# First norm by token halves, first tile pair multiplied plainly, squares added on VectorE

## The edit

The constants come in two transfers, the small ones (c, eps, pick) first, then the layer's parameters, then the rest. ScalarE squares the tiles of x, VectorE adds the squares up, and one pass of TensorE with the matrix of ones (two matmuls) sums over the partitions. The root and the reciprocal are taken by halves of 320 tokens, and the normalised tiles are made for all channels of the first half, then of the second. In layer 1 the modulation and the first half's reciprocal belong to the end of layer 0. The first pair (hv0, hx0) is multiplied plainly, with eight products, the first token half ahead of the second; T3 is built after h, T1, T2 and T4 after the sine arguments of the filters, for pair 1. The second filter product moves behind the first four products of pair 1, and the later filter products by half a pair. Waits of pair 0 elsewhere move to pair 1.

```diff
 LEVELS = [1, 2, 4, 8, 16, 32, 64]
 UNITS = 2 * NT
 MASKED_LEVELS = LEVELS[1:5]
-for _n, _w in ([("ident", 128), ("ones", 128), ("bones", 128), ("rot", 128), ("cos", 512), ("sin", 512),
-                ("feat", T), ("mfwd", 256), ("mbwd", 256), ("eps", 4), ("c", 256), ("pick", 4)]
+for _n, _w in ([("c", 256), ("eps", 4), ("pick", 4), ("ident", 128), ("ones", 128), ("bones", 128), ("rot", 128), ("cos", 512), ("sin", 512),
...
 
+        rstd, sq_sum = u_x
...
+            n_c = CCOL["ident"][0]
+            pool.dma_start(cst[:, 0:n_c], A["cst"][:, 0:n_c]).then_inc(c_in, 16)
+            pool.dma_start(par[:, :], A["par"][bass.ds(0, 1), :, :].rearrange("a p n -> (a p) n")).then_inc(par_in, 16)
+            pool.dma_start(cst[:, n_c:NCONST], A["cst"][:, n_c:NCONST]).then_inc(consts_in, 16)
             for l in range(DEPTH):
...
                     cols = slice(4 * T * i, 4 * T * (i + 1))
                     pool.dma_start(x[:, cols], A["x" if l == 0 else "y"][:, cols]).then_inc(x_back[i], 16)
                 if l < DEPTH - 1:
+                    pool.wait_ge(merged_ready, KD)
+                    pool.dma_start(par[:, :], A["par"][bass.ds(l + 1, 1), :, :].rearrange("a p n -> (a p) n")).then_inc(par_in, 16)
                     for k in range(KD):
                         pool.wait_ge(out_read, k + 1)
...
-            pe.wait_ge(consts_in, 16)
+            pe.wait_ge(c_in, 16)
             pe.wait_ge(sc_done, 1)
-            def sum_of_squares(k):
-                return wide_mm(1, ones, u_v[k % 2], k == 0, k == KD - 1)
...
                     rows_of_mod(0, q, ringslot(i))
-                    if n in (1, 2):
-                        k = 4 * n - 4 + q
-                        pe.wait_ge(sq_ready, k + 1)
-                        sum_of_squares(k).then_inc(sq_used if k < KD - 1 else sums_ready, 1)
+                if n == 2:
+                    pe.wait_ge(consts_in, 16)
+                    pe.wait_ge(sq_used, KD - 1)
+                    wide_mm(1, ones, sq_sum).then_inc(sums_ready, 1)
                 if n >= 1:
                     turn_row(mod_bank[:, 8 * (n - 1):8 * n], modrow[(n - 1) % 2]).then_inc(row_turned, 1)
...
+                def first_pair():
+
+                    pe.wait_ge(filt_copied, 1)
+                    hv, hx = weights("z", PAIRS[0][0]), weights("z", PAIRS[0][1])
+                    for part in range(2):
+                        for k in range(KD):
+                            pe.wait_ge(h_ready, KD * part + k + 1)
+                            right = ht(k)[:, HALF * part:HALF * (part + 1)]
+                            for m, w in enumerate((hv, hx)):
+                                i = mm(half_bank(2 * part + m), w[:, k * 128:(k + 1) * 128], right, k == 0, k == KD - 1)
+                                if part == 0 and k == 0 and m == 0:
+                                    i.then_inc(w_used, 1)
+                                if k == KD - 1 or (part == 1 and k == 3 and m == 1):
+                                    i.then_inc(z_prod, 1)
+                    pe.wait_ge(z_prod, 5)
+                    pe.sem_inc(w_used, 2)
+
...
-                        if n == 0:
-                            pe.wait_ge(t_ready, 2 * k + 2)
+                        if n == 1:
+                            pe.wait_ge(t_ready, 5 + k)
                         i = mm(half_bank(2), S1[:, k * 128:(k + 1) * 128], T1(k), k == 0, k == 3)
                     i.then_inc(z_prod, 1)
 
...
-                product5(0)
-                product6(0)
-                last_three(0)
-
+                first_pair()
+                first_four(1)
                 pe.wait_ge(hid_ready, 1)
                 wide_mm(6, fw[64:128, 0:64], hid[64:128, :], rows=slice(0, 64)).then_inc(hid_full, 1)
-                first_four(1)
                 last_three(1)
+                first_four(2)
                 pe.wait_ge(hid_ready, 2)
                 filters(0)
                 filters(1)
-                first_four(2)
+                last_three(2)
                 filters(2)
                 filters(3)
-                last_three(2)
                 first_four(3)
                 filters(4)
                 last_three(3)
...
-                        pe.wait_ge(sq_ready, KD + j)
-                        sum_of_squares(j - 1).then_inc(sq_used, 1)
                 if l < DEPTH - 1:
                     pe.wait_ge(mod_row, 8)
                     turn_row(mod_bank[:, 24:32], modrow[1]).then_inc(mods_ready, 1)
-                    pe.wait_ge(sq_ready, 2 * KD)
-                    sum_of_squares(KD - 1).then_inc(sums_ready, 1)
                     pe.wait_ge(sq_used, 2 * KD - 2)
+                    wide_mm(1, ones, sq_sum).then_inc(sums_ready, 1)
                 pe.sem_inc(layer_over, 1)
 
 
...
 
 
             def pre_square(k):
                 if k >= 2:
-                    act.wait_ge(sq_used, k - 1)
+                    act.wait_ge(sq_used, max(1, k - 2))
                 A_(u_v[k % 2], xt(k), ACT.Square).then_inc(sq_ready, 1)
+
+            def roots(n):
+
+                act.wait_ge(sums_ready, n + 1)
+                for part in range(2):
+                    A_(rstd[:, HALF * part:HALF * (part + 1)], ps[:, 512 + HALF * part:512 + HALF * (part + 1)], ACT.Sqrt,
+                       scale=1.0 / D, bias=eps(EPS_NORM)).then_inc(rt_ready, 1)
 
             def pre_copy_row(n):
                 act.wait_ge(w_used, 4 * n + 4)
...
 
             pre_copy_row(0)
             act.wait_ge(x_in, 16)
-            for k in range(KD - 2):
+            for k in range(KD):
                 pre_square(k)
             pre_copy_row(1)
-            pre_square(KD - 2)
-            pre_square(KD - 1)
             pre_copy_row(2)
+            roots(0)
             pre_copy_row(3)
             for l in range(DEPTH):
                 step.again()
                 act.wait_ge(x_ready, l + 1)
-                act.wait_ge(sums_ready, l + 1)
-                A_(u_x[0], wide(1), ACT.Sqrt, scale=1.0 / D, bias=eps(EPS_NORM)).then_inc(rt_ready, 1)
                 act.wait_ge(par_in, l * 16 + 16)
 
                 n_root = [0]
...
                     act.wait_ge(xn_ready, k + 1)
-                    for s, (lo, hi) in enumerate(((0, S), (S, T))):
+                    A_(ht(k)[:, 0:HALF], tA[2 + k % 2][:, 0:HALF], ACT.Identity, scale=dcol("A", 2 * k), bias=dcol("B", 2 * k)).then_inc(h_ready, 1)
+                for k in range(KD):
+                    act.wait_ge(xn_ready, KD + k + 1)
+                    for s, (lo, hi) in enumerate(((HALF, S), (S, T))):
                         i = A_(ht(k)[:, lo:hi], tA[2 + k % 2][:, lo:hi], ACT.Identity, scale=dcol("A", 2 * k + s), bias=dcol("B", 2 * k + s))
                         if s == 0:
                             i.then_inc(step.next(), 1)
...
+                for m, (o, b, after) in enumerate(((0, 0, 1), (T, 1, 2), (HALF, 2, 4), (T + HALF, 3, 5))):
+                    act.wait_ge(z_prod, after)
+                    A_(z[:, o:o + HALF], half_bank(b), ACT.Copy).then_inc(z_copied, 1)
+                act.wait_ge(z_copied, 4)
+                act.sem_inc(z_added, 3)
+                sine(0)
                 for j in range(JT):
-                    copied(j, 1)
-                    copied(j, 5)
-                    copied(j, 6)
-                    if j < 2:
-                        sine(j)
+                    if j:
+                        copied(j, 1)
+                        if j == 2:
+                            sine(1)
+                        copied(j, 5)
+                        copied(j, 6)
                     if j >= 2:
 
...
                 act.sem_inc(layer_over, 1)
 
 
...
             dve.sem_inc(x_ready, 1)
+
+            def square_added(k, before):
+
+                dve.wait_ge(sq_ready, (KD if before else 0) + k + 1)
+                if k > 1:
+                    dve.wait_ge(sq_used, before + k - 1)
+                TTn(sq_sum, u_v[0] if k == 1 else sq_sum, u_v[k % 2], ADD).then_inc(sq_used, 1)
+
+            mod = dcol("mod", 0, 48)
+            m3 = mod.rearrange("p (a n) -> p a n", n=2)
+
+            def modulation(n):
+
+                dve.wait_ge(par_in, n * 16 + 16)
+                dve.wait_ge(mods_ready, n + 1)
+                TTn(m3[:, 0:16, :], mod_bank.rearrange("p (a n) -> p a n", n=2), pcol("bada", 0, 16).unsqueeze(2).to_broadcast([128, 16, 2]), ADD).then_inc(step.next(), 1)
+                step.settle()
+                V.tensor_copy(dcol("B", 0, 16), dcol("mod", 0, 16)).then_inc(step.next(), 1)
+                STT(dcol("A", 0, 16).rearrange("p (a n) -> p a n", n=2), m3[:, 8:16, :], 1.0, pcol("g", 0, 8).unsqueeze(2).to_broadcast([128, 8, 2]), ADD, MUL).then_inc(step.next(), 1)
+                step.settle()
+
+            def root_inverted(part, value):
+
+                cols = rstd[:, HALF * part:HALF * (part + 1)]
+                dve.wait_ge(rt_ready, value)
+                V.reciprocal(cols, cols).then_inc(step.next(), 1)
+                step.settle()
+
```

(124 more changed lines are left out.)

5 lines of the change are left out of this document (removed).

## The program it belongs to

```python
def _rmsnorm(x, g, eps=1e-6):
    return x * lax.rsqrt(jnp.mean(x * x, axis=-1, keepdims=True) + eps) * g

def _layer(x, cvec, p, lam_init, ctx):
    mod = jax.nn.silu(cvec) @ p["w_ada"] + p["b_ada"]
    shift, scale, gate = jnp.split(mod, 3, axis=-1)
    h = _rmsnorm(x, p["norm_g"]) * (1.0 + scale[:, None, :]) + shift[:, None, :]
    z = h @ p["w_in"]        # split: Hyena, RWKV-7, attention, gates
    ...
    out = merged @ p["w_out"]
    return x + gate[:, None, :] * out
```

## The kernel as it stood

| what | value |
|---|---|
| device time, median | 2750.89 us |
| profiled execution, its own time / its span | 2752.66 us / 2750.9 us |
| busy: TensorE, VectorE, ScalarE, GpSimd | 92%, 44%, 29%, 21% |
| granted TensorE clock, mean | 0.963 |
| x landed, first square begins | 18.89 us |
| last of the 16 modulation weight tiles awaited until | 41.45 us |
| DMA engines busy, from about 2 to 24 us | 90% or more in nearly every slice |
| first normalised tile begins, layer 0 / layer 1 | 50.42 / 1414.44 us |
| end of the first pair, layer 0 / layer 1 | 83.1 / 1446.25 us |

### One profiled run, no edit

One profiled execution on the slowest core, in us unless ns is written; L12 is line 12 of the kernel. 1 busy time (PEld: TensorE's weight loads), 2 busy tenths in 40 slices (PEclk: granted clock), 3 DMA queues, 4 the chain that ended last, 5 costly groups with the idle time before them and its releaser, 6 DMA issues. The chain is left out here.

```text
span 2750.9 us, 58600 instructions
## 1 busy us (share of the span) xinstructions
PE 2527.5 (92%) x25144; PEld 1699.7 (62%) x25144; DVE 1204.0 (44%) x2168; ACT 799.4 (29%) x1514; POOL 564.5 (21%) x505
## 2 busy tenths in 40 slices
PE   5989997899899999999979999978998989999999
PEld 2547664566676767666545576645766666666665
DVE  3763426463736373221147534264645464632111
ACT  3221424443434342101022214155333333320110
POOL 1223220122222221111022322202131313121110
PEclk9999998999999999999999999999999999999999
DMA  6111121010101010321531121301010101012131
GB/s 260 46 44 60 62 84 46 24 34 27 35 27 35 27 35 28 107 69 63 191 136 54 35 69 50 126 1 39 25 37 24 39 19 42 20 69 81 61 107 69
DMA packets 41944, 165.64 MB, mean 60 GB/s; under 512 B 5184, under 2 KB 5184, under 8 KB 40160
## 3 DMA queue, kind: packets, MB, share of 16 engines
q1 hardware_dynamic: 35856, 131.09, 14.2%
q0 software_dynamic: 5840, 30.87, 2.9%
HBM read 149.88 MB, written 12.06 MB: 59 GB/s over the span
## 5 line engine op out<-in xcount | busy, mean ns | idle before, releaser
L729 PE MATMUL ps<-scr 32*32 32x32 f32 (+9 forms) x17704 | 679.6, 228 | 90.3 <-issue 31.7
L729 PEld LDWEIGHTS ps<-scr 32*32 32x32 f32 (+5 forms) x17704 | 523.4, 123 | 287.0 <-issue 232.3
L783 PE MATMUL ps<-x,ring 128*128 128x320 f32 x1184 | 363.7, 449 | 25.7 <-DVE scr L2051 22.6
L729 PE MATMUL ps<-h,ring 128*128 128x320 f32 x1184 | 366.6, 452 | 21.1 <-ACT h L1638 17.8
L783 PEld LDWEIGHTS ps<-x,ring 128*128 128x128 f32 x1184 | 225.8, 196 | 125.9 <-issue 46.2
L729 PEld LDWEIGHTS ps<-h,ring 128*128 128x128 f32 x1184 | 225.3, 197 | 122.9 <-issue 32.3
L2051 DVE TENSOR_TENSOR scr<-ps,scr 128x320 f32<-128x320 f32 x174 | 84.3, 490 | 445.8 <-PE ps L729 277.8
L587 POOL TENSOR_TENSOR ring<-ring,sums 128x512 f32<-128x512 f32 x66 | 90.7, 1374 | 763.0 <-PE ps L729 674.9
L1587 ACT ACTIVATE scr<-ps 128x320 f32<-128x320 f32 x174 | 75.5, 435 | 388.3 <-PE ps L729 289.7
L729 PE MATMUL ps<-h,sums 128*128 128x320 f32 x592 | 175.8, 437 | 0.2
L783 PE MATMUL ps<-h,ring 128*128 128x320 f32 x592 | 175.9, 438 | 0.0
(11 more groups left out here) (281 smaller groups left out, 2960.2 us busy)
## 6 DMA issues: line engine op xcount, KB each, us to landing
ring<-in_w SPq DMA_DIRECT2D x240, 512.0 KB, 3.5
spill<-x POOLq DMA_DIRECT2D x8, 640.0 KB, 3.3
scr<-spill POOLq DMA_DIRECT2D x2, 2560.0 KB, 9.6
x<-in_x SPq DMA_DIRECT2D x1, 2560.0 KB, 16.3
yc<-in_win POOLq DMA_DIRECT2D x2, 1280.0 KB, 8.7
x<-in_x POOLq DMA_DIRECT2D x2, 1280.0 KB, 7.8
out_y<-x POOLq DMA_DIRECT2D x8, 320.0 KB, 6.5
x<-out_y POOLq DMA_DIRECT2D x2, 1280.0 KB, 8.1
```

Source lines behind the costliest of these rows:

```text
L729: return nc.tensor.matmul(out, lhsT, rhs, start=start, stop=stop)
L783: return nc.tensor.matmul(out, lhsT, rhs, start=False, stop=stop, skip_group_check=True)
```

## Measured

New time over old: 0.9892, so faster.

The changed kernel takes 2722.06 us, the median of four runs (2716.82 to 2730.42), against 2751.69 us before: a ratio of 0.9892 with a 95% interval of 0.986 to 0.9923. That is 29.6 us faster; the forecast was 41, and its range of 2698 to 2724 holds the median, by 1.9 us: two of the four runs, 2724.21 and 2730.42, lie above it. The profiled execution, 2716.82 us, is the fastest of the four; its span is 2715.0 us.

The account below looks back on a forecast made before the run. TensorE bounds the kernel (92% busy) but waits where the change acts. Start 10, boundary 11 and first pairs 22 sum to 43, less a few for VectorE's queue: about 41 us, giving 2710 us, range 2698 to 2724.

Parts of the forecast that it names:

- The first pair: First tile pair, both layers: eight plain products take 21 us instead of 31.8; gain 11 us each, 22 in all.
- VectorE's longer queue: Before pair 1: differences are built behind the plain pair, pair 1 may wait a microsecond or so; a few us off 43.
- The boundary: Between the layers: seven of eight sums leave a full TensorE, 8 us; shorter reciprocal and modulation chain, 3 us.
- The start: First layer: split constants, sums off TensorE and reciprocal beside last weights start the first normalised tile near 40 us; gain 10.
- its way to the other side: VectorE holding up pairs 1 to 3 and a fresh wait for first weight tiles eat the gain: 2755 us; slower 0.02.

## Review

### Why the prediction held, and which of its terms did not

**The main cause.** The gain comes from the first tile pair being multiplied plainly, with the differences and the small filter products moved for it (these moves were not run without it). The kernel before with that alone took 2738.93 us against 2760.15, a ratio of 0.9914 (0.9887 to 0.994); the whole change on the same chip took 2735.57, 0.9912. The change without it took 2750.54 against 2753.76 on another chip, 0.9996 (0.9984 to 1.0009). Seven products are fewer than eight, but before the first pair could end TensorE stood idle. In layer 1 of the kernel before it waited 7.9 us between the first and the last of them: 1.6 for h, 0.33 for VectorE's differences, 0.62 for a copy of ScalarE and 5.34 for an addition of VectorE. Its last product then ran at the lower clock level, 4.61 us in place of 2.32. The addition waited for its turn and not for its data, as the timeline before shows: the product that it adds ended at 1434.15, and VectorE came to the additions (L2051) at 1440.61, behind the sine arguments of the filters (L2020 to L2026).

```profile
1430.33 0.81 PE L783 MATMUL ps<-x,sums 128*128 128x320 f32 x2 [0.33 <-DVE x L2083]
1431.76 2.39 PE L783 MATMUL ps<-x,ring 128*128 128x320 f32 x8 [0.62 <-ACT scr L1587]
...
1435.48 0.95 DVE L2020 TENSOR_SCALAR scr<-ps,par 64x640 f32<-64x640 f32 x1
...
1440.09 0.49 DVE L2026 TENSOR_SCALAR scr<-scr 64x640 f32<-64x640 f32 x1
1440.61 1.28 DVE L2051 TENSOR_TENSOR scr<-ps,scr 128x320 f32<-128x320 f32 x3
```

The plain pair needs only h, with nothing to add up, and the differences are built beside it. Not tried was the other way out: seven products with these additions ahead of the sine arguments. As an estimate from the same rows, that could save up to 5.34 + 2.29 = 7.6 us in layer 1, where the plain pair saved 9.1. So the runs show that the plain pair carries the gain, and not that the gain needs it.

**The first pair, forecast 11 us in each layer: nearly right.** From the first normalised tile to the end of the last product it fell from 32.7 to 22.0 us in layer 0 and from 31.8 to 22.7 in layer 1, 10.7 and 9.1 us; the forecast had 21 us for the plain pair. In a second trace it took 25.9 us in layer 0, with a wait for a weight tile, and 22.5 in layer 1. The trace of the kernel before shows a granted clock of 0.50, the lower level of 1.2 GHz, over the late last product of layer 1 (1441.6 to 1446.3 us), after the wait for VectorE. The Trainium skill, "TensorE: Matmul & The Clock Gate", section "What's actually happening", calls the throttled state the default that activity releases; the trace agrees, with 0.50 behind the wait and 1.00 from 1452.4 to 1454.8 us, and by that rule a wait costs more than its length.

**VectorE's longer queue, forecast to cost a few us (43 less 2): right in kind, 8.6 in size, and mostly given back.** From the end of the first pair to the first transpose of the taps' product, which follows pair 3, it took 56.2 and 56.9 us before and 60.6 and 61.2 after, 4.3 us more in each layer, with waits of 0.75 to 2.42 us for VectorE's additions. The transposes and transforms behind them took 4.2 us less in layer 0 and 3.0 in layer 1 (24.9 to 20.7 and 23.7 to 20.7 us), a gain that the forecast had no term for. There a wait for ScalarE among the transposes fell from 2.13 to 1.0 us, and the first 16 matmuls of the transforms took 7.13 us in place of 10.09 and 8.83; in layer 0 the granted clock over them was 0.70 before and 1.00 after. The kernel with the plain pair alone shows the same 20.8 and 20.7 us, the change without it 23.7 and 23.6.

**The boundary, forecast 11 us (8 for seven sums of squares taken off TensorE, 3 for a shorter chain behind them): 9.0 in the trace.** The stretch of the additions into x fell from 78.1 to 71.6 us with the sums on VectorE, 6.5 in place of 8. Between its first and its last addition only six sums stood, and the place of the seventh went to VectorE's own last sum: from the last addition to TensorE's last pass with the ones it is 3.07 us before and 3.08 after. From the last addition to the first normalised tile it fell from 11.4 to 8.9, 2.5 in place of 3. The forecast's own terms for these 3 us come to 2.0 (2.1 for half of the reciprocal and 0.7 for the modulation, less 0.8 for an addition). It left out ScalarE's table load of 1.28 us, which stood between the sums and the root before (at 1407.50) and is done ahead of the last pass now (at 1380.48).

**The start, forecast 10 us: the sum's weakest term.** The first normalised tile did come 9.8 us sooner (50.42 to 40.61), but hardly by the early constants: with one transfer for all of them it came at 42.2. The sums on VectorE alone brought it to 46.7. And what a sooner first tile is worth depends on the weights. Before the change the pair's first product began at 53.62 us. In one trace of the changed kernel it began at 43.16; in another TensorE waited 5.49 us, until 47.72, for the pair's second weight tile, whose transfer shared the DMA engines with the 2.3 MB that GpSimd had requested from 37.80 on. By the order of the requests this tile's came at 38.29 us in the first of the two traces, between GpSimd's, and at 39.35 in the second, behind them. The forecast had this wait only as part of its way to the other side. The Trainium skill, "DMA: Bandwidth & Descriptors", section "Issuing engines are not separate DMA queues", says that transfers from all issuing engines run on the same 16 DMA engines; this wait agrees with it, as far as the order of the requests shows. Whether holding GpSimd's transfers back would remove the wait was not tried.

**The step that failed** is the adding up of start and boundary, 10 + 11 us, in full beside the pairs' 22. The whole change and the plain pair alone lie 3.4 us apart by the medians on one chip, and their intervals, 5 and 7 us to either side, leave room for more but hardly for 21; the stretches that the change touches are 12.4 us shorter for the whole change by its trace on that chip. All parts but the plain pair brought 3.2 us by the medians, with an interval that includes none. There the trace shows where it went: start and boundary were 18.8 us shorter, but with seven products the earlier, halved norm made the first pair longer, 37.0 us in place of 32.7 in layer 0 and 39.5 in place of 31.8 in layer 1: by that trace the differences wait for both halves. The sums on VectorE alone, which the forecast held to be worth 8 at the boundary and some of the start, brought 4.5 (0.9986, 0.9969 to 1.0002).

**What stays open.** Cut at the same instructions, the stretches that the change touches are 37.2 and 31.2 us shorter in its two traces, and the medians show 29.6 and 24.6. The stretches that it doesn't touch took 2321.7 and 2337.9 us in all, against 2320.4 before. In the stretch of attention's score reductions, which is among them, the time goes with the granted clock (in layer 0 of the changed kernel 75.2 us at 0.89 in one trace, 80.1 at 0.80 in the other). But the change without the plain pair showed 80.1 and 80.3 us at 0.80 there too, and 2327.4 us in all. With one or two traces of each kernel, whether the change makes the untouched stretches slower or executions simply differ can't be told. The forecast was right in its sign and its main term, and 11 us too large in its middle. That its range held the median, by 1.9 us, is partly luck: two of the four runs lay above it, and on the second chip the gain was 24.6 us, where the range asks for at least 27 below the 2750.89 that it started from.

### What to carry to other kernels

A scheme that saves multiplications by sums is worth a second look where TensorE has nothing else to do: for the first tiles behind a norm the plain product was faster here (the waits and a half-pace product gone, about 10 us a layer), while the sums were built beside it. What the scheme waited for most was not the sums of its inputs (0.33 us) but an addition that stood behind other work in VectorE's order (5.34 us), so that order is the other thing to try. Before moving work ahead of a stage, look for what the stage waits for next: here the earlier norm met a weight transfer in layer 0 and, with seven products, the differences. Test a change of several parts by each side, the main part alone and all but it: here 0.9914 and 0.9996 settled what a sum of trace intervals could not.

### Unexpected of the hardware

Stretches with the same instructions differed by up to 13 us between executions (layer 0's untouched stretch 1160.6 to 1172.9, layer 1's 1158.9 to 1171.8), and by 10.1 us between two traces of one kernel. In layer 0's attention stage of that kernel the mean granted clock was 0.89 in one trace and 0.80 in the other, over 75.2 and 80.1 us. And a 512 KB weight tile went with about 5 us of the start: requested at 38.29 us, between another engine's transfers, it let the pair begin at 43.16, and at 39.35, behind them, at 47.72.
